# Seven-product pairs everywhere: five in every gate part and in the output group of a one-layer attention trunk

## The chip, the core and the metric

One core of a Trainium2 chip runs the whole program. The metric is the device time in microseconds (us), the median of several runs. The engines are called PE (TensorE, matrix products), ACT (ScalarE), DVE (VectorE), POOL (GpSimd) and SP (SyncE, which here issues the transfers).

## The reference

One layer of a streaming encoder over 256 positions of width 2048, all in float32. Cut to what matters here:

```
h = rmsnorm(x)                                   # (256, 2048)
(qa..zc, ga, gb, gc) = split(h @ w_in)           # ga, gb, gc: (256, 2048) each
ya, yb, yc = three attention branches * silu(z)  # (256, 1024) each
merged = sigmoid(ga) * (ya @ w_pa) + sigmoid(gb) * (yb @ w_pb) + sigmoid(gc) * (yc @ w_pc)
x = x + merged @ w_o                             # w_o: (2048, 2048)
out = rmsnorm(x, final_g)
```

The three attention branches (window, sparse top-k, chunked) run ahead of the part that is changed.

## The kernel before

**Precision.** Every float32 operand is split in two parts, a rounded one and the rest. Each weight piece (128 partitions, up to 1024 columns) comes by DMA into a ring `raw` of six slots; ACT writes its rounded part `w_hi` (`hi`, L606), DVE the rest `w_lo` as a difference (`lo`, L847), both into rings of six pieces. A product of float32 blocks is then three matmuls: high with high, high with low, low with high, each 128 x 128 against 128 x 512.

**Chunks and pieces.** The work is a fixed list of chunks, each a run of pieces with a global number g. Each engine has its own program, written out over g in order. ACT and DVE prepare piece g + 4 in their step g (`FAR` is 4). ACT may write the ring slot of piece g only when PE has used piece g - 6 (semaphore `used`). PE begins a piece when its `w_lo` is there (`lo_ready`). For each branch b the list has: gate part G(b,0), two projection chunks P, G(b,1), two P. The end of the list is `o(0,0)` (eight pieces, output columns 0 to 511), the output group G(3,0) (output columns 512 to 1535) and `o(0,3)` (eight pieces, columns 1536 to 2047).

**Groups.** A G chunk multiplies 256 x 2048 by 2048 x 1024 as eight pairs of blocks. A plain pair takes 8 products: two pieces "h" of 4 products. A pair "S" takes 7 products, by sums of blocks, in four pieces with 2, 1, 2 and 2 products ("11 22", "21 12", "U1 U3", "U2 U4"). The first, second and last two are 1024, 512 and 1024 columns wide; the U pieces are not loaded, DVE forms them as sums of loaded blocks in `usum` (`sum_13`, L1049, 128x1024; `sum_24`, L1059 and L1061, 128x512 each), in its steps six and five ahead of the U1 U3 piece. The sums of the left operand (`h_sum`, split as `s_hi` and `s_lo`) are formed once for the three gates, and once more for the output group from `merged`, by DVE (`h_add` L1070, `h_combine` L1079 to L1085), ACT (`sums_hi` L704) and DVE (`sums_lo` L1092). In the second forming `NS_OUT` says how many pairs they are made for.

**Before**, all gate parts but the first have five S pairs (`hShShShShSh`, 59 products), G(0,0) has four (60 products) and the output group has three (`hhShhShhShhhh`, 61 products, 22 pieces). Product number 2, the first one in an "11 22" piece, goes to PSUM bank 2. In the output group banks 2 and 3 still hold the result of `o(0,0)`, so PE waits before the first "11 22" for `residual()` (L1149: bank plus x into `out_rows`, two instructions on DVE):

```
if n in (2, 3) and j == uses[0] and b == 3:
    pe.wait_ge(sum_ready, NT)
```

In `o(0,3)` the last six pieces are held in the ring: PE does row block t = 0 of all of them first, then t = 1. The tail of each row block is on the path to the end: DVE adds x in two halves (L1346), ACT squares each half (L826), DVE forms the mean in two steps (L1350, L1354), POOL takes the power (L594), DVE and ACT scale (L1360, L1362, L831), and the rows are stored by eight transfers of 256 KB.

Of the kernel before, what the change touches and what calls it, by code (L numbers as in the profile page):

```python
# [10 lines left out]
ACT = mybir.ActivationFunctionType  # L11

P = 128
SEQ, D = 256, 2048
NT = SEQ // P
# [5 lines left out]
CH = 512  # L21
# [8 lines left out]


NS = 5
NS_OUT = 3


def branch(b):
# [3 lines left out]

def group_pieces(b, u):

    order = "hhShhShhShhhh" if b == 3 else FIRST_ORDER if (b, u) == (0, 0) else "hShShShShSh"
    n = order.count("S")
    pieces, summed, plain = [], 0, 0
    for k in order:
        if k == "S":
            pieces += [(part, summed) for part in ("11 22", "21 12", "U1 U3", "U2 U4")]
            summed += 1
        else:  # L50
            pieces.append((("p 11 22", "p 21 12")[plain % 2], n + plain // 2))
            plain += 1
    return pieces


FIRST_ORDER = "hShhShhShhSh"
BANK = (0, 6, 2, 3, 5, 4, 1, 7)


# [83 lines left out]
OUT_SUMS = FIRST[AT["G", 3, 0]]  # L143
# [56 lines left out]
def hybrid_trunk(nc, x, x_t, w_s, bias, ckv_g, sink, final_g, out):  # L200
# [3 lines left out]
    with ExitStack() as ctx:  # L204
# [35 lines left out]
        ssq_o = sb("ssq_o", [P, NT, 5])  # L240
# [260 lines left out]
        @block.sync  # L501
        def _(sp):
            def load(g):

                if g not in RAW_OF:
                    return
                d = RAW_OF[g]
                n = 1024 if g in PART else width(g)
                if d >= RAWS:
                    last = LOADED[d - RAWS]  # L510
                    sp.wait_ge(lo_ready, last + 1)
                    if last in PART and PART[last][2] in ("11 22", "21 12"):
                        sp.wait_ge(u_sum, 2 * sum(k <= last + 2 for k in SUMS))
                sp.dma_start(raw[:, d % RAWS, 0:n], w_s[d, :, 0:n]).then_inc(raw_in[d % RAWS], 16)

            def load_bias(p):

                wait(sp, biased, 4 * (p - 1))
                sp.dma_start(bias_t[:, p % 2, :, :], bias[p].rearrange("p (h n) -> p h n", h=2)
                             ).then_inc(bias_in[p % 2], 16)  # L520

            bias_at = {FIRST[AT["q", 0, 2]]: 0, FIRST[AT["q", 0, 3]]: 1}
            for p in range(2, NPAIR):
                bias_at[SLOT_G[2 * (p // 2) - 3] + 6 + p % 2] = p

            for j in range(8):
                if j > 0:
                    sp.dma_start(x_cols(2 * j, 2), x_t[:, 16 + 2 * SEQ * j:16 + 2 * SEQ * (j + 1)]
                                 ).then_inc(xT_in[j], 16)
                if j < 2:  # L530
                    sp.dma_start(raw[:, j, 0:KW], w_s[j, :, 0:KW]).then_inc(raw_half[j], 16)
                    sp.dma_start(raw[:, j, KW:2 * KW], w_s[j, :, KW:2 * KW]).then_inc(raw_in[j], 16)
                else:
                    load(j)
            sp.dma_start(ckvg, ckv_g.to_broadcast([P, LAT])).then_inc(ckvg_in, 16)
            sp.dma_start(sinks[:, 0:16], sink.to_broadcast([P, 16])).then_inc(sink_in, 16)
            for g in range(8, NPIECE):
                load(g)
                if g in (10, 11):
                    sp.dma_start(x_rows[:, g - 10, :], x_v[:, g - 10, :]).then_inc(x_in[g - 10], 16)  # L540
                if g in bias_at:
                    load_bias(bias_at[g])
                if g == FIRST[AT["P", 2, 1]]:
                    sp.wait_ge(yT_lo, 6)
                    sp.dma_start(x_res, x_v).then_inc(res_in, 16)
                    sp.wait_ge(used, END["P", 1, 3])
                    sp.dma_start(fin_g, final_g.rearrange("(a n) -> a n", a=1).to_broadcast([P, D])
                                 ).then_inc(fing_in, 16)
            for t in range(NT):
                for u, scaled, by_scalar in ((2, 1, 1), (0, 2, 1), (1, 2, 2), (3, 3, 2)):  # L550
                    cols = slice(CH * u, CH * (u + 1))
                    if t == 0 or u in (0, 2):
                        sp.wait_ge(normed, 3 * t + scaled)
                        sp.wait_ge(by_act, 2 * t + by_scalar)
                        sp.dma_start(out_v[:, t, cols], x_res[:, t, cols]).then_inc(stored, 16)
            sp.wait_ge(stored, 16 * 8)
# [42 lines left out]
        def _(sc):  # L599
# [220 lines left out]
                    tanh_chunk(c)  # L820

            for t in range(NT):
                for half in range(2):
                    sc.wait_ge(sum_ready, NT * (3 + t) + half + 1)
                    part = slice(CH * 3 + SEQ * half, CH * 3 + SEQ * (half + 1))
                    nc.scalar.activation(merged_v[:, t, part], out_rows[t][:, part], ACT.Square,  # L826
                                         accum_out=ssq_o[:, t, 3 + half:4 + half]).then_inc(sq_ready, 1)
                sc.wait_ge(gained, 3 + t)
                sc.wait_ge(rstd_ready, 3 + t)
                for cols in (slice(1280, 1536), slice(512, 1024)):  # L830
                    nc.scalar.activation(x_res[:, t, cols], x_res[:, t, cols], ACT.Copy, scale=rstd[:, 2, t:t + 1]  # L831
                                         ).then_inc(by_act, 1)
            sc.wait_ge(by_act, 4)
            sc.dma_start(out_v[:, 1, CH:2 * CH], x_res[:, 1, CH:2 * CH]).then_inc(stored, 16)
            sc.wait_ge(normed, 6)
            sc.dma_start(out_v[:, 1, 3 * CH:4 * CH], x_res[:, 1, 3 * CH:4 * CH]).then_inc(stored, 16)


        @block.vector
        def _(ve):  # L840
# [222 lines left out]
            def h_add(k, again=0):  # L1063

                ve.wait_ge(used, END["P", 2, 3] if again else END["uv", 0, 1])
                if again:
                    ve.wait_ge(mT_lo, 6)
                m = NS_OUT if again else NS
                n = slice(8 * k, 8 * k + m)
                nc.vector.tensor_tensor(h_sum[:, 0:m, k, :, :].rearrange("p n t s -> p n (t s)"),  # L1070
                                        h_hi[:, n, :].bitcast(F32), h_lo[:, n, :].bitcast(F32), ALU.add
                                        ).then_inc(h_summed, 1)
# [51 lines left out]
            def add_x(t):  # L1124

                ve.wait_ge(g_comb, 4 * sums_of(LAST_O))
                nc.vector.tensor_tensor(out_rows[t][:, middle], out_rows[t][:, middle], x_res[:, t, middle], ALU.add
                                        ).then_inc(x_added, 1)
# [14 lines left out]
            def residual():  # L1143

                c = AT["o", 0, 0]
                ve.wait_ge(used, FIRST[c + 1])
                ve.wait_ge(res_in, 16)
                for t in range(NT):
                    nc.vector.tensor_tensor(out_rows[t][:, 0:CH], bank[base(c) + t][:, :], x_res[:, t, 0:CH], ALU.add  # L1149
                                            ).then_inc(sum_ready, 1)  # L1150
# [25 lines left out]
            for c, (kind, b, u) in enumerate(CHUNKS):  # L1176
                for j in range(PIECES[c]):
# [53 lines left out]
                    if kind == "q" and b == 0:  # L1231
# [16 lines left out]
                        if n == 9:  # L1248
# [1 line left out]
                            ve.wait_ge(mask_ready, 2)  # L1250
                            nc.vector.scalar_tensor_tensor(work[:, :], work[:, :], IH ** -0.5, causal[:, :],
                                                           ALU.mult, ALU.add).then_inc(idx_score, 1)
                    if g == OUT_SUMS:
                        residual()
                    if g == OUT_SUMS + 6:
                        gain_first()
                    if g - OUT_SUMS in (20, 21):
                        add_x(g - OUT_SUMS - 20)
                    if c == LAST_O:
                        if j in (0, 5):  # L1260
                            finish_out(j // 5)
                        if j == 1:
                            gain_out(0)
                    if g == OUT + 3:
                        h_add(0, 1)
# [33 lines left out]
                        sum_24(g + FAR + 1)  # L1299
                    if g == GATES + 1:  # L1300
                        silu_product(c - 1)
                    if (kind, b, u) == ("P", 2, 3) and j >= 1:
                        transpose_lo(2 * j - 2)
                        transpose_lo(2 * j - 1)
# [28 lines left out]
            for t in range(NT):  # L1333
# [10 lines left out]
                for half in range(2):  # L1344
# [1 line left out]
                    nc.vector.tensor_tensor(out_rows[t][:, part], bank[base(c) + t][:, SEQ * half:SEQ * (half + 1)],  # L1346
                                            x_res[:, t, part], ALU.add).then_inc(sum_ready, 1)
                ve.wait_ge(part_mean, 2 * t + 1)
                ve.wait_ge(sq_ready, 5 + 2 * t)
                nc.vector.tensor_scalar(mean_h[:, t:t + 1], ssq_o[:, t, 3:4], 1.0 / D, mean_f[:, t:t + 1],  # L1350
                                        ALU.mult, ALU.add).then_inc(part_mean, 1)
                ve.wait_ge(part_mean, 2 * t + 2)
                ve.wait_ge(sq_ready, 6 + 2 * t)
                nc.vector.tensor_scalar(mean_sq[:, 2, t:t + 1], ssq_o[:, t, 4:5], 1.0 / D, mean_h[:, t:t + 1],  # L1354
                                        ALU.mult, ALU.add).then_inc(mean_ready, 1)
                ve.wait_ge(rstd_ready, 3 + t)
                ve.wait_ge(gained, 3 + t)
# [427 lines left out]
```

## Time and profile before

| what | value |
|---|---|
| median of 3 runs | 943.88 us (943.62 to 944.23) |
| the profiled execution | 943.62 us, of which the span in the trace is 941.8 us |
| PE busy | 932.4 us, 99% |
| DVE busy | 768.5 us, 82%; in the last third of the span near 90% and more |
| ACT busy | 534.8 us, 57% |
| granted TensorE clock | 0.998 of full |

The span begins with the first instruction of the trace and ends with the last landing. The chain of work that ended last is PE for 97% of the span.

### The profile page before, as it was taken

The numbers are of one execution on the slowest core, as the hardware profiler recorded it, in microseconds if no ns is written. First come the engines' busy times: TensorE is split into PE (matmuls) and PEld (weight loads), VectorE is DVE, ScalarE is ACT, GpSimd is POOL, SyncE is SP. The second block draws the span as 40 slices with busy tenths as digits, with TensorE's granted clock in tenths as the row PEclk, the third lists the DMA queues.
The fourth block names the chain that finished last, engine by engine and source line by source line (L and its number), as shares of the span: only waits on it lengthen the run. The fifth ranks groups of instructions, "written<-read, shape, count | busy, mean of one in ns | idle before, by whom it ended". The sixth has DMA issues, their size and how long they took to land.

```text
span 941.8 us, 13760 instructions
## 1 busy us (share of the span) xinstructions
PE 932.4 (99%) x5066; PEld 793.9 (84%) x5066; DVE 768.5 (82%) x1312; ACT 534.8 (57%) x916; POOL 25.1 (3%) x34
## 2 busy tenths in 40 slices
PE   9999999999999999999999999999999999999996
PEld 8888888888888888888888888888888888888885
DVE  6585765777756777889998899899998999988993
ACT  7663544456536565667755556465564564754552
POOL 0020000000011110000000000000000000000000
PEclk9999999999999999999999999999999999999999
DMA  8954753566567775556557557456565694674552
GB/s 330 363 182 139 257 154 131 212 221 231 184 179 224 224 224 191 190 191 212 180 181 243 179 187 249 164 205 204 195 226 179 201 370 166 222 246 136 179 179 89
DMA packets 57074, 193.52 MB, mean 205 GB/s; under 512 B 6448, under 2 KB 9392, under 8 KB 56368
## 3 DMA queue, kind: packets, MB, share of 16 engines
q1 hardware_dynamic: 54128, 188.71, 57.5%
q0 software_dynamic: 2304, 3.15, 1.9%
q8 instruction: 40, 0.66, 0.3%
q10 hardware_dynamic: 576, 0.79, 0.2%
q14 instruction: 26, 0.21, 0.1%
HBM read 187.38 MB, written 2.10 MB: 201 GB/s over the span
## 4 chain that ended last, share of the span: by engine, by line
PE 97%; issue 1%; DMA 1%; DVE 1%; ACT 0%; POOLq 0%; POOL 0%; DVEq 0%; SPq 0%; ACTq 0%
PE bank L1436 23%; PE bank L1446 12%; PE bank L1488 10%; PE bank L1487 10%; PE bank L1486 10%; PE bank L1412 8%; PE bank L1413 8%; PE bank L1411 8%; PE bank L1421 2%; PE bank L1373 2%; PE bank L1547 1%; PE bank L1577 1%; DMA raw<-in_w_s_dram 1%; PE bank L1570 0%; PE bank L1601 0%
## 5 line engine op out<-in xcount | busy, mean ns | idle before, releaser
L847 DVE TENSOR_TENSOR w_lo<-raw,w_hi 128x1024 fp32r<-128x1024 f32 (+2 forms) x328 | 369.1, 1154 | 45.7 <-ACT w_hi L606 44.6
L606 ACT ACTIVATE w_hi<-raw 128x1024 fp32r<-128x1024 f32 (+2 forms) x328 | 317.5, 1002 | 64.9 <-PE bank L1488 25.3
L1436 PE MATMUL bank<-hT,w_hi 128*128 128x512 f32 x976 | 236.5, 392 | 0.2 <-DVE big L948 0.2
L1436 PEld LDWEIGHTS bank<-hT,w_hi 128*128 128x128 f32 x976 | 178.4, 188 | 34.8 <-DVE big L948 0.4
L1446 PE MATMUL bank<-hT,w_lo 128*128 128x256 f32 x976 | 132.1, 284 | 0.0
L1446 PEld LDWEIGHTS bank<-hT,w_lo 128*128 128x128 f32 x976 | 126.4, 191 | 6.6 <-issue 0.9
L606 ACT ACTIVATE w_hi<-usum 128x1024 fp32r<-128x1024 f32 x64 | 68.1, 1064 | 101.2 <-DVE usum L1049 68.3
L1486 PE MATMUL bank<-w_hi,hT 128*128 128x512 f32 x288 | 112.0, 389 | 0.0
L1487 PE MATMUL bank<-w_lo,hT 128*128 128x512 f32 x288 | 112.0, 389 | 0.0
L1488 PE MATMUL bank<-w_hi,hT 128*128 128x512 f32 x288 | 112.0, 389 | 0.0
L847 DVE TENSOR_TENSOR w_lo<-usum,w_hi 128x1024 fp32r<-128x1024 f32 x64 | 78.0, 1222 | 3.6 <-ACT w_hi L606 3.6
L1411 PE MATMUL bank<-w_hi,ybuf 128*128 128x512 f32 x200 | 78.2, 391 | 0.0
L1412 PE MATMUL bank<-w_lo,ybuf 128*128 128x512 f32 x200 | 77.8, 389 | 0.0
L659 ACT ACTIVATE gate<-bank 128x256 f32<-128x256 f32 x69 | 22.7, 382 | 96.6 <-PE bank L1436 88.0
L1487 PEld LDWEIGHTS bank<-w_lo,hT 128*128 128x128 f32 x288 | 54.1, 188 | 11.2
L1486 PEld LDWEIGHTS bank<-w_hi,hT 128*128 128x128 f32 x288 | 54.1, 188 | 11.2
L1488 PEld LDWEIGHTS bank<-w_hi,hT 128*128 128x128 f32 x288 | 54.1, 188 | 11.2
L1413 PE MATMUL bank<-w_hi,ybuf 128*128 128x512 f32 x136 | 52.9, 389 | 0.0
L1413 PE MATMUL bank<-w_hi,hT 128*128 128x512 f32 x128 | 49.8, 389 | 0.0
L1486 PE MATMUL bank<-w_hi,s_hi 128*128 128x512 f32 x128 | 49.8, 389 | 0.0
L1487 PE MATMUL bank<-w_lo,s_hi 128*128 128x512 f32 x128 | 49.8, 389 | 0.0
L1488 PE MATMUL bank<-w_hi,s_lo 128*128 128x512 f32 x128 | 49.8, 389 | 0.0
(211 smaller groups left out, 1117.2 us busy)
## 6 DMA issues: line engine op xcount, KB each, us to landing
raw<-in_w_s_dram SPq DMA_DIRECT2D x314, 512.0 KB, 4.4
bias_t<-in_bias_dram SPq DMA_DIRECT2D x24, 384.0 KB, 3.2
bias_t<-chosen POOLq DMA_DIRECT2D x16, 192.0 KB, 6.8
raw<-in_w_s_dram SPq DMA_DIRECT2D x6, 456.0 KB, 7.5
merged<-in_x_dram SPq DMA_DIRECT2D x2, 1024.0 KB, 12.8
raw<-in_w_s_dram SPq DMA_DIRECT2D x8, 256.0 KB, 3.2
big<-in_x_dram SPq DMA_DIRECT2D x1, 2048.0 KB, 9.7
big<-in_x_t_dram SPq DMA_DIRECT2D x7, 256.0 KB, 6.7
```

The lines of the kernel that those rows point to most:

```text
L606: nc.scalar.activation(halves(g)[0], source(g), ACT.Copy).then_inc(hi_ready, 1)
L659: nc.scalar.activation(gate[:, n % 2, SEQ:CH] if KINDS[c] != "iq" else gate[:, n // 2, SEQ * (n % 2):SEQ * (n % 2 + 1)], bank[base(c) + n] ...
L847: nc.vector.tensor_tensor(low, source(g), high.bitcast(F32), ALU.subtract).then_inc(lo_ready, 1)
L1373: return nc.tensor.transpose(dst, src, ident[0:n, 0:n])
L1411: mm(acc, xh, wh[:, e, :], start=kt == 0, stop=False)
L1412: mm(acc, xh, wl[:, e, :], start=False, stop=False)
L1413: ins = mm(acc, xl, wh[:, e, :], start=False, stop=kt == n_kt - 1)
L1436: ins = mm(bank[base(c) + n][:, :], wh[:, e, n * P:(n + 1) * P], hl_t[:, n_kt * j + e, :, :], start=j == 0 and e == 0, stop=last and e == ...
L1446: ins = mm(bank[base(c) + n][:, 0:SEQ], wl[:, e, n * P:(n + 1) * P], hl_t[:, n_kt * j + e, 0, :], start=False, stop=last and e == n_kt - 1)
L1486: mm(acc, left[0], wh, start=start, stop=False)
L1487: mm(acc, left[0], wl, start=False, stop=False)
L1488: return mm(acc, left[1], wh, start=False, stop=stop)
```

## The change

- G(0,0) and the output group get the order of the other gate parts, five S pairs. The output group goes from 22 to 26 pieces, G(0,0) from 24 to 26. `NS_OUT` goes from 3 to 5, and with it the width of the second forming of the sums (h_add 768 to 1280 columns, h_combine 384 to 640, the second s_hi and s_lo part 512 to 1536).
- `residual()` moves from DVE's step `OUT_SUMS` (first piece of the output group) to the end of the step before it.
- `add_x` (L1127, output columns 512 to 1535 plus x, one instruction for each row block) moves from the last two steps of the output group into `o(0,3)`: steps 0 and 3. `finish_out(0)` goes from step 0 to 1, `gain_out(0)` from 1 to 2.
- In the tail, ACT squares the first half alone; DVE squares and sums the second half with one `tensor_tensor_reduce` that also adds the mean so far. ACT issues one output transfer instead of two, SP seven instead of six.

```
-NS_OUT = 3
+NS_OUT = 5
...
-    order = "hhShhShhShhhh" if b == 3 else FIRST_ORDER if (b, u) == (0, 0) else "hShShShShSh"
+    order = "hShShShShSh"
...
-                    if t == 0 or u in (0, 2):
+                    if t == 0 or u != 1:
                         sp.wait_ge(normed, 3 * t + scaled)
                         sp.wait_ge(by_act, 2 * t + by_scalar)
...
             for t in range(NT):
-                for half in range(2):
-                    sc.wait_ge(sum_ready, NT * (3 + t) + half + 1)
-                    part = slice(CH * 3 + SEQ * half, CH * 3 + SEQ * (half + 1))
-                    nc.scalar.activation(merged_v[:, t, part], out_rows[t][:, part], ACT.Square,
-                                         accum_out=ssq_o[:, t, 3 + half:4 + half]).then_inc(sq_ready, 1)
+                sc.wait_ge(sum_ready, NT * (3 + t) + 1)
+                part = slice(CH * 3, CH * 3 + SEQ)
+                nc.scalar.activation(merged_v[:, t, part], out_rows[t][:, part], ACT.Square,
+                                     accum_out=ssq_o[:, t, 3:4]).then_inc(sq_ready, 1)
...
-            sc.wait_ge(normed, 6)
-            sc.dma_start(out_v[:, 1, 3 * CH:4 * CH], x_res[:, 1, 3 * CH:4 * CH]).then_inc(stored, 16)
...
-                    ve.wait_ge(mT_lo, 6)
+                    ve.wait_ge(mT_lo, 6 + k)
...
-                    if g == OUT_SUMS:
-                        residual()
                     if g == OUT_SUMS + 6:
                         gain_first()
-                    if g - OUT_SUMS in (20, 21):
-                        add_x(g - OUT_SUMS - 20)
                     if c == LAST_O:
-                        if j in (0, 5):
+                        if j in (0, 3):
+                            add_x(j // 3)
+                        if j in (1, 5):
                             finish_out(j // 5)
-                        if j == 1:
+                        if j == 2:
                             gain_out(0)
...
+                    if g == OUT_SUMS - 1:
+                        residual()
...
-                ve.wait_ge(sq_ready, 5 + 2 * t)
-                nc.vector.tensor_scalar(mean_h[:, t:t + 1], ssq_o[:, t, 3:4], 1.0 / D, mean_f[:, t:t + 1],
-                                        ALU.mult, ALU.add).then_inc(part_mean, 1)
+                ve.wait_ge(sum_ready, NT * (3 + t) + 2)
+                part = slice(CH * 3 + SEQ, CH * 4)
+                nc.vector.tensor_tensor_reduce(
+                    out=merged_v[:, t, part], in0=out_rows[t][:, part], in1=out_rows[t][:, part], scale=1.0 / D,
+                    scalar=mean_f[:, t:t + 1], op0=ALU.mult, op1=ALU.add, accum_out=mean_h[:, t:t + 1]
+                ).then_inc(part_mean, 1)
                 ve.wait_ge(part_mean, 2 * t + 2)
-                ve.wait_ge(sq_ready, 6 + 2 * t)
-                nc.vector.tensor_scalar(mean_sq[:, 2, t:t + 1], ssq_o[:, t, 4:5], 1.0 / D, mean_h[:, t:t + 1],
+                ve.wait_ge(sq_ready, 5 + t)
+                nc.vector.tensor_scalar(mean_sq[:, 2, t:t + 1], ssq_o[:, t, 3:4], 1.0 / D, mean_h[:, t:t + 1],
                                         ALU.mult, ALU.add).then_inc(mean_ready, 1)
```

## Rows read from the trace of the kernel before

**Rows 1.** The page: busy time of PE, and the granted clock in 40 slices.

```profile
PE 932.4 (99%) x5066; PEld 793.9 (84%) x5066; DVE 768.5 (82%) x1312; ACT 534.8 (57%) x916; POOL 25.1 (3%) x34
...
PEclk9999999999999999999999999999999999999999
```

**Rows 2.** The waits of PE, whole span: total us, times, longest.

```profile
PE bank L1601 <- DVE hT L1162: 1.4, 1, 1.4
PE bank L1436 <- DVE big L948: 0.2, 1, 0.2
```

**Rows 3.** Timeline of PE (start us, us): the output group's first matmuls, the next chunk's first.

```profile
870.71 0.39 PE L1486 MATMUL bank<-w_hi,hT 128*128 128x512 f32 x1
870.94 0.39 PE L1487 MATMUL bank<-w_lo,hT 128*128 128x512 f32 x1
...
912.19 0.39 PE L1411 MATMUL bank<-w_hi,hT 128*128 128x512 f32 x1
```

**Rows 4.** Timeline of DVE, one "S, h" of gate part G(2,1).

```profile
797.45 1.22 DVE L1049 TENSOR_TENSOR usum<-raw 128x1024 f32<-128x1024 f32 x1
798.58 0.69 DVE L847 TENSOR_TENSOR w_lo<-raw,w_hi 128x512 fp32r<-128x512 f32 x1
799.18 0.69 DVE L1059 TENSOR_TENSOR usum<-usum,raw 128x512 f32<-128x512 f32 x1
799.91 0.69 DVE L1061 TENSOR_TENSOR usum<-usum,raw 128x512 f32<-128x512 f32 x1
800.52 2.44 DVE L847 TENSOR_TENSOR w_lo<-usum,w_hi 128x1024 fp32r<-128x1024 f32 x2
802.87 2.35 DVE L847 TENSOR_TENSOR w_lo<-raw,w_hi 128x1024 fp32r<-128x1024 f32 x2
805.14 1.22 DVE L1049 TENSOR_TENSOR usum<-raw 128x1024 f32<-128x1024 f32 x1
```

**Rows 5.** Timeline of DVE from the second forming of sums to `residual()`.

```profile
857.35 0.95 DVE L1070 TENSOR_TENSOR h_sum<-hT 128x768 f32<-128x768 f32 x1
...
862.37 0.56 DVE L1085 TENSOR_TENSOR h_sum<-h_sum 128x384 f32<-128x384 f32 x1
865.01 1.22 DVE L847 TENSOR_TENSOR w_lo<-raw,w_hi 128x1024 fp32r<-128x1024 f32 x1 [2.08 <-ACT w_hi L606]
...
873.22 0.68 DVE L1149 TENSOR_TENSOR big<-bank,big 128x512 f32<-128x512 f32 x1
```

**Rows 6.** Timeline of ACT in the same stretch.

```profile
862.96 1.06 ACT L704 ACTIVATE s_hi<-h_sum 128x1024 fp32r<-128x1024 f32 x1 [4.53 <-DVE h_sum L1085]
863.93 1.04 ACT L606 ACTIVATE w_hi<-raw 128x1024 fp32r<-128x1024 f32 x1
```

**Rows 7.** Timeline of DVE: the first forming of sums, at the full widths.

```profile
396.46 1.48 DVE L1070 TENSOR_TENSOR h_sum<-hT 128x1280 f32<-128x1280 f32 x1
...
414.94 0.82 DVE L1079 TENSOR_TENSOR h_sum<-h_sum 128x640 f32<-128x640 f32 x1
...
439.23 2.89 DVE L1092 TENSOR_TENSOR s_lo<-h_sum,s_hi 128x1024 fp32r<-128x1024 f32 x2
```

**Rows 8.** Timeline of PE and DVE at the start of G(0,0).

```profile
473.33 0.39 PE L1486 MATMUL bank<-w_hi,hT 128*128 128x512 f32 x1
...
478.98 2.35 DVE L847 TENSOR_TENSOR w_lo<-raw,w_hi 128x1024 fp32r<-128x1024 f32 x2
```

**Rows 9.** Timeline of DVE and ACT, the tail of row block 1 up to the last issue.

```profile
934.15 0.76 DVE L1346 TENSOR_TENSOR rows<-bank,big 128x256 f32<-128x256 f32 x2 [2.90 <-PE bank L1413]
...
934.61 0.42 ACT L826 ACTIVATE merged<-rows 128x256 f32<-128x256 f32 x1 [4.97 <-DVE rows L1346]
...
935.62 0.21 DVE L1354 TENSOR_SCALAR mean_sq<-ssq_o,mean_h 128x1 f32<-128x1 f32 x1 [0.19 <-ACT merged L826]
...
938.11 0.47 ACTq L836 DMA_DIRECT2D out_dram<-big  x1
```

**Rows 10.** Line L873, DVE's reducing operation: ns min/median/max, first and last start.

```profile
L873 DVE CUSTOM_DVE_ANT_0 scores<-bank,bias_t x96: 283/289/425, 155.7 to 455.8; 128x128 f32<-128x128 f32 x64, 128x256 f32<-128x256 f32 x32
```

**Rows 11.** Timeline of PE: eight 128x512 matmuls at the start, after an idle stretch.

```profile
1.45 3.78 PE L1601 MATMUL bank<-hT 128*128 128x512 f32 x8 [1.45 <-DVE hT L1162]
```

More of the change, by code:

```diff
@@ L53, in group_pieces @@
     return pieces
-FIRST_ORDER = "hShhShhShhSh"
 BANK = (0, 6, 2, 3, 5, 4, 1, 7)
```

## The prediction, made before the kernel was run

> **What bounds the kernel now.** I read the page first. PE is busy 99% of the span at the full granted clock [rows 1], and the list of its waits has two small entries, 1.4 us at the very start and 0.2 us early on [rows 2]. From the first gate part to the last matmul PE waits for nothing. So time is matmuls times their spacing: 0.227 us from one 128x512 matmul to the next, and 61 products of three matmuls between 870.71 and 912.19, which is 41.48 us or 0.680 us a product [rows 3].
>
> The share of DVE is the second thing to see. In a gate part with five S pairs, one "S, h" takes DVE 805.14 - 797.45 = 7.69 us with no idle time [rows 4], and PE 11 x 0.680 = 7.48 us. DVE loses 0.21 us on PE with each such pair; it lives on a lead of up to four pieces which it brings into the group. The `w_lo` of the third U1 U3 piece is done there at 800.52 + 1.17 = 801.7 [rows 4]. PE begins that piece at 803.2, counted back from 870.71: `o(0,0)` and the two P chunks are 16 pieces of 12 matmuls, 43.5 us, with four groups of transposes among them, some 3.5 us, and the gate part has 30 products from that piece to its end, 20.4 us. The lead is down to 1.5 us there. It is enough, but DVE is a bound just under PE's.
>
> **The change, part by part.** Times are in the time of the span before; all after G(0,0) come 0.68 us earlier, which is added at the end.
>
> *Products.* One less in G(0,0), two less in the output group: 3 x 0.680 = -2.04 us. It is all gain only where DVE keeps up.
>
> *DVE in G(0,0).* The second S now begins one piece earlier. PE starts the group at 473.33, and DVE's step for piece 6, the second "11 22", begins at 478.98 [rows 8]. After a `w_lo` of 1.14 us comes `sum_13` at 480.12, and the U1 U3 `w_lo` is done 800.52 + 1.17 - 797.45 = 4.24 later [rows 4], at 484.36. PE needs it after 18 products (4, 7, 4, then 2 and 1), at 473.33 + 12.24 = 485.57. Lead 1.2 us, then 0.21 less at each of the three that follow: 0.6 us at the last. No stall. ACT's share is hidden under this. If it fails it costs the difference, tenths of a us. I cost it at 0, with 0 and +0.5 as bounds (one more instruction of 1.14 us in DVE's queue, less the lead of 0.6).
>
> *The second forming of the sums.* It is now as wide as the first. Durations at full width [rows 7] instead of those of before [rows 5]: h_add 1.48 for 0.95, combine 0.82 for 0.56, and s_lo for 1536 columns 1.67 (the two of 439.23 take 2.80 to the next start, less 1.13 for the first) for 0.6. In order from 857.35: h_add until the next start 1.41, `w_lo` 1.14, h_add 1.49 with its wait, combines 3 x 0.85 + 0.82: ended at 864.8, where before it was 862.37 + 0.56 = 862.93 [rows 5]. ACT's s_hi is queued ahead of the next `w_hi` (0.97 from one start to the other, then 1.04 [rows 6]), so `w_hi` of piece 1 of the output group ends at 866.85 and DVE can go on at 866.87, not at 865.01. DVE idles 2.1 us before that, as before [rows 5], and can't use it.
>
> *DVE from there to `residual()`.* The first S is piece 1 now, no longer piece 2, so its sums come a step earlier, ahead of `residual()`. In program order: `w_lo` piece 1 (1.14), s_lo first (1.13), `sum_13` (1.13), `w_lo` piece 2, 512 wide (0.61), s_lo second (1.67), `sum_24` (0.72 + 0.61), `w_lo` piece 3 (1.14), `residual()` (0.60 + 0.68). The sum is 9.43, the end 876.3. Moving it one step earlier puts it behind the same queue; it only takes one 1.14 us `w_lo` out from in front.
>
> *What PE does.* The first "11 22" comes after one h piece, at 870.71 + 2.72 = 873.43 (before: after two, at 876.15, with `residual()` over at 873.82 + 0.68 = 874.5; 1.65 us to spare). Its first product goes to bank 2 and waits for `residual()`. So PE stands 876.33 - 873.43 = **2.9 us**. Behind that instruction everything of PE is queued. Bounds: the result of `o(0,0)` is there at 870.7, and two DVE instructions are 1.3 us, so with DVE free the stall is 0. At the other end, one more `w_lo` in the queue makes it 4.0.
>
> *Does the stall come on top of DVE's lag?* No, it replaces it. After `residual()` DVE's next `sum_13` is at 879.65 and, with `gain_first` (1.2 us) in between, the third at 888.56; from there 7.69 us a pair. The `w_lo` of the U1 U3 pieces at 13, 18 and 23 are done at 892.8, 900.5 and 908.2. PE after the stall needs them at 893.3, 900.8 and 908.3. It just fits, with 0.1 us left. Without the stall PE would want the last at 905.4 and wait 2.8 us there all the same. Two bounds, the bank and DVE's throughput, give nearly the same. On top of it 0 to +0.3.
>
> *The end of DVE's queue.* `combine`, then `o(0,3)` with two `add_x` and a gain in its steps. The group ends at 876.33 + 55 x 0.680 = 913.73. DVE's `w_lo` of piece 7 of `o(0,3)` comes at 925.8, PE wants it at 925.97: another 0.2 us lead. That is because DVE comes out of the group with no lead and add_x (1.14 us each) now stands in `o(0,3)`. `finish_out(1)` is over at 928, 0.6 us after PE's row block 0; that delays the tail of block 0, which has until PE's end at 935.6 and needs to 933.8. The tail of block 0 is hidden so. `g_copied`, which PE awaits before `o(0,3)`, is done as in the gate parts a us before. +0.1 taken for these thin leads, bounds 0 and +1.1 (one add_x).
>
> *The tail.* Before, from the first add at 934.15 to the last mean step at 935.62 [rows 9] two ACT squares follow each other. Now ACT's one ends at about 935.12 (934.61 and 0.51), DVE's reducing operation starts at 934.93 and takes, by the nearest row, 0.425 (128x256 [rows 10]) and a read of the sum behind it, some 0.1, to 935.45: -0.15. Bounds -0.4 (as for 128 columns) and +0.3 (twice as long). The last transfer, issued by ACT at 938.11 behind another, goes to SP, which issues it when `normed` is 6, 0.1 us earlier: -0.05, bounds -0.3 and +0.3. Together -0.2.
>
> *At nothing:* the wait for `mT_lo` 7 instead of 6 (both transposes are done a step before), ACT's wider s_hi and more U pieces (ACT is free about 40% of the group), the loads (three fewer in flight per time, none new).
>
> **Sum:** -2.04 + 2.9 + 0.1 - 0.2 = +0.75. On the profiled execution's 943.62 this is 944.4, on the median of 943.88 it is 944.6. I predict **944.6**.
>
> **Rivals.**
> 1. *No stall, products are gain* (faster). DVE's queue is shorter than I count, or bank 2 is free in time. It needs `residual()` and later w_lo pieces 2.5 us sooner. Against it: each term has a row. For it: the 2.1 us of DVE's idle time before 865.01 is ACT's doing, and may shrink. -2.04 - 0.2: 941.6.
> 2. *The clock falls* (slower). PE has not stood since the first microseconds. Eight matmuls after an idle stretch took 3.78 us [rows 11], which less a drain of 0.2 is some 0.44 each, twice the 0.227; eight such would cost 1.7 us. Decides if the stall is long enough to lower the granted clock. 944.6 + 1.7 = 946.3. The trace has no idle stretch of this length in its middle, so the rows leave it open. The Trainium skill (TensorE: Matmul & The Clock Gate, Part 1: The HAM clock gate) says that an idle array falls back to 1.2 GHz and needs sustained work to come back; by that rule this stall is a candidate, and the trace agrees with it only for the start of the program.
> 3. *DVE's thin leads break* (no change to slower). The leads of 0.6, 0.1 and 0.2 us are smaller than the spread of my steps; a late DVE start at several of them adds up to 1.5 us: 945.4 to 946.1.
> 4. *The tail is a loss*: reducing operation and SP's queue at their upper bounds, +0.6: 945.4.
>
> **How the numbers follow.** Chances: forecast 0.60 (own range 943.9 to 945.3), rival 1 0.15, rival 2 0.09, rival 3 0.12, rival 4 0.04. The range goes from rival 1 to rival 2: 941.6 to 946.3. A measurement tells this kernel from no change at about 0.2%, or 1.9 us: 942.0 to 945.8. Faster is rival 1, 0.15. Slower is rival 2 and some of the rest, 0.17. Same is 0.68.
>
> **What would show it.** In the waits of PE: a new entry, L1486 waiting for DVE L1149, once, 2.9 us, one h piece into the output group, and the group lasting about 43.0 us instead of 41.48. G(0,0) at 59 x 0.680 = 40.1 us without idle time. DVE near 100% busy from there on. The granted clock 1.0 throughout; a dip in the slice near 875 is rival 2. In the tail, the mean step ending 0.15 us sooner after the last matmul. The prediction is wrong if PE has no wait in the output group (then 941.6), if it waits over 4 us, or if waits for L847 appear in the gate parts, whose orders were not meant to change.

## The result, and the profile after

| | before | changed |
|---|---|---|
| median | 943.27 us (15 runs, 942.98 to 944.64) | 945.98 us (15 runs, 944.52 to 947.43) |
| ratio of the two | | 1.0023, interval 1.0016 to 1.0031 |
| span of the profiled execution | 941.8 us | 944.5 us |

The changed kernel is slower by 0.23%, some 2.2 us by the ratio. Its executions do not lie around one time. Sorted, seven take 944.52 to 945.22 (the middle one 944.79) and eight 945.98 to 947.43 (the middle near 946.2), with nothing between. The median falls in the upper group by one execution: with one fewer there it would have been 945.22. The forecast, 944.6, describes the lower group and rival 2, 946.3, the upper.

The TensorE clock granted on average over an execution is on record for all 15. It is 0.998 of full in each of the seven lower ones and 0.996 or 0.997 in each of the eight upper ones. The step is small, since the low stretch shown below is short beside 945 us, and other kernels here reach 0.997 without a second group of times, so this supports the split and does not prove it.

The profiled execution is of the upper group. First the waits of PE, to be held against [rows 2]:

```profile
PE bank L1485 <- DVE rows L1145: 2.9, 1, 2.9
PE bank L1600 <- DVE hT L1158: 1.4, 1, 1.4
PE bank L1435 <- DVE big L944: 0.2, 1, 0.2
```

One new entry: the first product of an "11 22" waits for `residual()`. (L1485 to L1487 are the three matmuls L1486 to L1488 of before, L1145 is L1149, L843 is L847.) Its place, in the timeline of PE (start us, duration us):

```profile
870.04 0.39 PE L1485 MATMUL bank<-w_hi,hT 128*128 128x512 f32 x1
...
872.54 0.39 PE L1487 MATMUL bank<-w_hi,hT 128*128 128x512 f32 x1
875.80 0.47 PE L1485 MATMUL bank<-w_hi,hT 128*128 128x512 f32 x1 [2.88 <-DVE rows L1145]
876.11 0.39 PE L1486 MATMUL bank<-w_lo,hT 128*128 128x512 f32 x1
...
876.82 0.63 PE L1486 MATMUL bank<-w_lo,s_hi 128*128 128x512 f32 x1
877.25 0.63 PE L1487 MATMUL bank<-w_hi,s_lo 128*128 128x512 f32 x1
877.67 0.63 PE L1485 MATMUL bank<-w_hi,hT 128*128 128x512 f32 x1
...
880.20 0.40 PE L1485 MATMUL bank<-w_hi,s_hi 128*128 128x512 f32 x1
880.44 0.40 PE L1486 MATMUL bank<-w_lo,s_hi 128*128 128x512 f32 x1
...
914.93 0.39 PE L1410 MATMUL bank<-w_hi,hT 128*128 128x512 f32 x1
```

Twelve matmuls into the group PE stands for 2.88 us. It starts again near the spacing of before, and a microsecond later the matmuls are 0.43 us apart for 3.4 us, then 0.23 again. The windows over this stretch (us, busy time of PE, its weight loads, DVE, ACT, POOL; then the granted clock) have it as a clock at about half, that is at the lower of its two levels, 1.2 GHz, for most of the third window:

```profile
868.00:872.00 4.00, 4.00 (x19) 3.33 (x18) 4.00 (x5) 1.15 (x2) 0.00 (x0) 1.00 0.00 0
872.00:876.00 4.00, 1.12 (x6) 0.65 (x5) 3.97 (x6) 2.65 (x3) 0.00 (x0) 1.00 0.39 126
876.00:880.40 4.40, 4.40 (x13) 3.49 (x13) 4.40 (x5) 2.34 (x7) 0.00 (x0) 0.61 0.63 232
880.40:884.00 3.60, 3.60 (x17) 2.94 (x16) 3.56 (x5) 2.74 (x3) 0.00 (x0) 1.00 0.25 56
```

Note "PE 4.40 busy" in the third: busy time does not show a slow clock, the count does (13 matmuls where the window before the wait has 19 in less time). The page's 40 slices show only 9s, since a slice is 23.6 us.

The group lasts 914.93 - 870.04 = 44.89 us, where [rows 3] have 41.48. Of it 59 x 0.680 = 40.12 is work at full clock and 2.88 the wait. The other 1.89 is mostly the clock: from start to start the stand costs 3.03 and not 2.88 (872.54 to 875.80 less one spacing of 0.227), the next spacing 0.08 more, and some 1.65 are left for the clock. The end of the group is 2.74 us later than before, and the span 2.7 us longer.

DVE, in the stretch that answers to [rows 5]:

```profile
856.68 1.49 DVE L1066 TENSOR_TENSOR h_sum<-hT 128x1280 f32<-128x1280 f32 x1
...
866.22 1.23 DVE L843 TENSOR_TENSOR w_lo<-raw,w_hi 128x1024 fp32r<-128x1024 f32 x1 [2.07 <-ACT w_hi L605]
867.37 1.22 DVE L1088 TENSOR_TENSOR s_lo<-h_sum,s_hi 128x1024 fp32r<-128x1024 f32 x1
868.50 1.22 DVE L1045 TENSOR_TENSOR usum<-raw 128x1024 f32<-128x1024 f32 x1
869.64 0.68 DVE L843 TENSOR_TENSOR w_lo<-raw,w_hi 128x512 fp32r<-128x512 f32 x1
870.24 1.75 DVE L1088 TENSOR_TENSOR s_lo<-h_sum,s_hi 128x1536 fp32r<-128x1536 f32 x1
871.91 0.68 DVE L1055 TENSOR_TENSOR usum<-usum,raw 128x512 f32<-128x512 f32 x1
872.63 0.69 DVE L1057 TENSOR_TENSOR usum<-usum,raw 128x512 f32<-128x512 f32 x1
873.24 1.22 DVE L843 TENSOR_TENSOR w_lo<-usum,w_hi 128x1024 fp32r<-128x1024 f32 x1
874.37 0.68 DVE L1145 TENSOR_TENSOR big<-bank,big 128x512 f32<-128x512 f32 x1
874.97 0.68 DVE L1145 TENSOR_TENSOR rows<-bank,big 128x512 f32<-128x512 f32 x1
```

With the 0.68 us of G(0,0) taken off, the queue stands where the prediction put it. `residual()` ends at 875.65; the prediction's 876.3 less the 0.68 us of G(0,0) is 875.6.

### The profile page after: what moved, and what is told of

It is laid out like the page before. It is cut to its first block, busy times and chain, and to the rows that moved or that the text cites. A ratio compares the mean times of both kernels' runs of the same rounds, so it can differ in the third digit from the quotient of the medians.

```text
span 944.5 us, 13783 instructions
## 1 busy us (share of the span) xinstructions
PE 932.4 (99%) x5057; PEld 793.0 (84%) x5057; DVE 784.1 (83%) x1329; ACT 537.6 (57%) x918; POOL 25.1 (3%) x34
## 4 chain that ended last, share of the span: by engine, by line
PE 95%; issue 1%; DVE 1%; DMA 1%; ACT 0%; POOLq 0%; POOL 0%; DVEq 0%; SPq 0%; ACTq 0%
PE bank L1435 23%; PE bank L1445 12%; PE bank L1486 10%; PE bank L1485 10%; PE bank L1487 10%; PE bank L1411 7%; PE bank L1410 7%; PE bank L1412 7%; PE bank L1420 2%; PE bank L1372 2%; PE bank L1546 1%; PE bank L1576 1%; DMA raw<-in_w_s_dram 1%; PE bank L1569 0%; PE bank L1600 0%
## 5 line engine op out<-in xcount | busy, mean ns | idle before, releaser
L843 DVE TENSOR_TENSOR w_lo<-raw,w_hi 128x1024 fp32r<-128x1024 f32 (+2 forms) x328 | 366.9, 1148 | 38.1 <-ACT w_hi L605 37.5
L605 ACT ACTIVATE w_hi<-raw 128x1024 fp32r<-128x1024 f32 (+2 forms) x328 | 314.3, 996 | 51.4 <-PE bank L1412 21.7
L1435 PE MATMUL bank<-hT,w_hi 128*128 128x512 f32 x976 | 236.5, 392 | 0.2 <-DVE big L944 0.2
L1435 PEld LDWEIGHTS bank<-hT,w_hi 128*128 128x128 f32 x976 | 178.4, 188 | 34.8 <-DVE big L944 0.4
L605 ACT ACTIVATE w_hi<-usum 128x1024 fp32r<-128x1024 f32 x70 | 74.4, 1063 | 110.1 <-DVE usum L1045 75.7
L1485 PE MATMUL bank<-w_hi,hT 128*128 128x512 f32 x273 | 106.5, 390 | 2.9 <-DVE rows L1145 2.9
L1486 PE MATMUL bank<-w_lo,hT 128*128 128x512 f32 x273 | 106.4, 390 | 0.0
L1487 PE MATMUL bank<-w_hi,hT 128*128 128x512 f32 x273 | 106.4, 390 | 0.0
L843 DVE TENSOR_TENSOR w_lo<-usum,w_hi 128x1024 fp32r<-128x1024 f32 x70 | 85.3, 1222 | 2.4 <-ACT w_hi L605 2.3
L1485 PEld LDWEIGHTS bank<-w_hi,hT 128*128 128x128 f32 x273 | 51.4, 188 | 14.0 <-issue 3.3
L1487 PEld LDWEIGHTS bank<-w_hi,hT 128*128 128x128 f32 x273 | 51.4, 188 | 10.7
L1486 PEld LDWEIGHTS bank<-w_lo,hT 128*128 128x128 f32 x273 | 51.4, 188 | 10.6
L1486 PE MATMUL bank<-w_lo,s_hi 128*128 128x512 f32 x140 | 55.0, 393 | 0.0
L1487 PE MATMUL bank<-w_hi,s_lo 128*128 128x512 f32 x140 | 54.9, 392 | 0.0
L1485 PE MATMUL bank<-w_hi,s_hi 128*128 128x512 f32 x140 | 54.8, 391 | 0.0
L1412 PE MATMUL bank<-w_hi,hT 128*128 128x512 f32 x128 | 49.8, 389 | 0.0
```

The costliest lines, as they stand in the source:

```text
L605: nc.scalar.activation(halves(g)[0], source(g), ACT.Copy).then_inc(hi_ready, 1)
L843: nc.vector.tensor_tensor(low, source(g), high.bitcast(F32), ALU.subtract).then_inc(lo_ready, 1)
L1412: ins = mm(acc, xl, wh[:, e, :], start=False, stop=kt == n_kt - 1)
L1435: ins = mm(bank[base(c) + n][:, :], wh[:, e, n * P:(n + 1) * P], hl_t[:, n_kt * j + e, :, :], start=j == 0 and e == 0, stop=last and e == ...
L1485: mm(acc, left[0], wh, start=start, stop=False)
L1486: mm(acc, left[0], wl, start=False, stop=False)
```

## The experiments

All were timed beside the kernel before on the same chip; its median there was 943.58 us for the first four and 943.31 us for the last three.

**1. The output group as before, the rest changed.**

```
-NS_OUT = 5
+NS_OUT = 3
-    order = "hShShShShSh"
+    order = "hhShhShhShhhh" if b == 3 else "hShShShShSh"
...
     (residual, add_x, finish_out, gain_out at their old steps)
```

> Output group as before (three S pairs, NS_OUT 3, residual and add_x in their old places); five S pairs in G(0,0) and the new tail stay. Theory A (the loss is all in the output group: a 2.9 us wait of PE for residual, and in about half the executions a lowered clock behind it): no wait of PE past the start, 0.68 us gained in G(0,0) and some tenths in the tail, 0.8 to 0.9 us less than before, and no second cluster of times. Rival B (the two clusters of times, 1.4 us apart, come from elsewhere, the tail or G(0,0)): the times still spread over 1.4 us or more, and the kernel is not faster than before.

Measured: 942.75 us (11 runs, 942.22 to 943.00), 0.83 us less than before, ratio 0.9992 (0.9983 to 1.0001). PE has no wait past the start and there is no second group of times. So G(0,0) and the tail are harmless; both the loss and the two groups of times come from the output group or from the instructions that moved with it.

**2. The new tail alone** (experiment 1 with G(0,0) back at four S pairs).

```
+    order = "hhShhShhShhhh" if b == 3 else "hShhShhShhSh" if (b, u) == (0, 0) else "hShShShShSh"
```

> The kernel before with the new tail alone. Theory A: 0.0 to 0.3 us less than before (the mean step 0.15 us sooner after the last matmul). Rival B: slower than before by up to 0.6 us, if the reducing operation and SP's queue of seven transfers cost what their upper bounds say.

Measured: 943.50 us (943.05 to 943.65), ratio 0.9998 (0.9990 to 1.0007). The tail is worth nothing that can be measured, in either direction. By difference G(0,0) gives 0.75 us, its product 0.68; the intervals of the two ratios overlap, so it is the trace, 40.12 us for 59 products, that shows this gain.

**3. Two h pieces first, still five S pairs.**

```
-    order = "hShShShShSh"
+    order = "hhShShShSSh" if b == 3 else "hShShShShSh"
```

> The changed kernel with the output group in the order hhShShShSSh: still five S pairs, but two h pieces ahead of the first. PE comes to bank 2 2.7 us later, residual ends at the same point, so the wait of 2.9 us at the bank shrinks to some 0.1. Theory A (DVE's work in the group is a bound of its own, as large as the wait): PE waits for w_lo instead, in several places (the third, fourth and fifth U1 U3 piece, about 0.8, 0.2 and 1.8 us), the group lasts 43 us as in the changed kernel, and the time is 944.4 to 944.8, without executions near 946 if the pieces of the wait are too short to lower the clock. Rival B (the bank is the only cause): the group lasts 40.2 us and the time is 941.5 to 942.0.

Measured: 944.58 us (944.45 to 945.16), ratio 1.0012 (1.0003 to 1.0020), no execution near 946. The waits of PE:

```profile
PE bank L1485 <- DVE w_lo L843: 1.7, 2, 1.5
PE bank L1600 <- DVE hT L1158: 1.4, 1, 1.4
PE bank L1485 <- DVE rows L1145: 0.2, 1, 0.2
```

The wait at the bank is gone but for 0.2 us, and in its place PE waits for `w_lo`, the longest at the last U1 U3 piece. The timeline there, first PE, then DVE:

```profile
905.09 0.40 PE L1487 MATMUL bank<-w_hi,hT 128*128 128x512 f32 x1
906.97 0.51 PE L1485 MATMUL bank<-w_hi,s_hi 128*128 128x512 f32 x1 [1.48 <-DVE w_lo L843]
```

```profile
902.63 1.22 DVE L1045 TENSOR_TENSOR usum<-raw 128x1024 f32<-128x1024 f32 x1
903.76 0.69 DVE L843 TENSOR_TENSOR w_lo<-raw,w_hi 128x512 fp32r<-128x512 f32 x1
904.37 0.69 DVE L1055 TENSOR_TENSOR usum<-usum,raw 128x512 f32<-128x512 f32 x1
905.09 0.69 DVE L1057 TENSOR_TENSOR usum<-usum,raw 128x512 f32<-128x512 f32 x1
905.70 2.43 DVE L843 TENSOR_TENSOR w_lo<-usum,w_hi 128x1024 fp32r<-128x1024 f32 x2
```

DVE has no idle time between these rows. The last row is two instructions, and PE starts again when the first of them is done, 1.27 us after its start. The group lasts 43.30 us (869.37 to 912.67), 3.18 over its work. In the changed kernel wait and clock together are 4.77 over it, and 3.12 in experiment 4, where the clock stays up. Theory A stands: with the bank taken out of the way the products' gain still does not come, since DVE's lag is a bound as large. The wait list shows 1.9 of the 3.2 us; stands at two more pieces (0.38 and 0.11 us late at 892.72 and 900.75) and wider spacings after each stand make the rest.

**4. Work in place of the wait.** Twelve added matmuls into bank 0, unused at that point, whose result is overwritten, ahead of the wait.

```
+                        if n == 2:
+                            for k in range(12):
+                                mm(bank[0][:, :], h_hi[:, 0, 0:P], h_hi[:, 0:2, :], start=True, stop=True)
                         pe.wait_ge(sum_ready, NT)
```

> The changed kernel with 12 added matmuls of 128x512 into the unused bank 0 ahead of the wait for residual, 2.7 us of work whose result is overwritten. Theory A (the idle stretch lowers the granted clock in some executions, and that is the second cluster of times): PE's wait shrinks to 0.2 us, residual ends at the same point, and all executions take 944.5 to 945.0, so the median falls by about 1.3 us though work is added; granted clock 1.0 throughout. Rival B (the clock falls for another reason at this place, or the clusters are the chip's own): the times stay in two clusters, or each rises by the added work.

Measured: 945.06 us (944.28 to 945.43), ratio 1.0015 (1.0006 to 1.0024), no execution in the upper group. PE:

```profile
873.13 2.88 PE L1512 MATMUL bank<-hT 128*128 128x512 f32 x12
876.07 0.50 PE L1485 MATMUL bank<-w_hi,hT 128*128 128x512 f32 x1
```

The windows of the same two stretches as in the changed kernel:

```profile
872.00:876.00 4.00, 4.00 (x18) 3.00 (x16) 3.96 (x7) 2.29 (x3) 0.00 (x0) 1.00 0.31 89
876.00:880.40 4.40, 4.34 (x20) 3.56 (x20) 4.40 (x5) 2.52 (x6) 0.00 (x0) 1.00 0.62 227
```

`residual()` gates the same product as before, PE is merely not idle, and the granted clock is 1.00 where it was 0.61. The group lasts 43.24 us (870.41 to 913.65) and not 44.89. With nothing saved and 2.7 us of work added, the median is 0.9 us lower than the changed kernel's (0.8 us by the ratios, whose intervals overlap). What decides is the groups: none of 11 executions at 945.98 or above, where the changed kernel has 8 of 15. That shows the idle stretch to be the cause of the lower clock and of the upper group of times. Its spread, 1.15 us, is wider than I had expected; part of it lies ahead of the group, which begins at 870.41 here, at 870.04 in the changed kernel and at 869.37 in experiments 1 and 3.

**5. Four S pairs in the output group.**

```
-NS_OUT = 5
+NS_OUT = 4
-    order = "hShShShShSh"
+    order = "hhShhShhShSh" if b == 3 else "hShShShShSh"
```

> The changed kernel with four S pairs in the output group (order hhShhShhShSh, NS_OUT 4), two h pieces ahead of the first. Theory A (what costs is DVE's work up to the bank and inside the group, and four pairs leave it enough lead): residual ends near 874.6 on the clock of the kernel before, PE comes for the bank at 876.15, no wait of PE in the group, 60 products; the time is 0.68 us below that of the kernel with three pairs (942.75), so 942.0 to 942.2. Rival B (the lead is already used up at four pairs): waits of PE for w_lo of 0.7 us or more eat the product, 942.7 or above.

Measured: 942.07 us (941.62 to 942.62), ratio 0.9986 (0.9977 to 0.9995). PE waits for nothing in the group and it lasts 40.80 us (869.83 to 910.63), which is 60 x 0.680 to the hundredth. `residual()` is over in time:

```profile
872.55 0.68 DVE L1145 TENSOR_TENSOR big<-bank,big 128x512 f32<-128x512 f32 x1
873.15 0.68 DVE L1145 TENSOR_TENSOR rows<-bank,big 128x512 f32<-128x512 f32 x1
```

PE comes for the bank after eight products, at 875.27. This version beats both kernels, the one before by 1.2 us and the changed one, by the two ratios, by some 3.5 us.

**6. `gain_first` out of the group** (experiment 3 with DVE's 1.2 us moved behind the last `w_lo`).

```
-                    if g == OUT_SUMS + 6:
-                        gain_first()
...
                         if j == 2:
                             gain_out(0)
+                        if j == 6:
+                            gain_first()
```

> The kernel with five S pairs and two h pieces first, with gain_first (two instructions, 1.2 us on DVE) moved from the output group to step 6 of o(0,3), behind the last w_lo. Theory A (the group is bound by DVE's sum of work): PE's waits for w_lo, 1.7 us in all there, shrink by 1.2 us to 0.5, and the time falls from 944.58 to 943.3 to 943.6, if the tail of row block 0 still ends ahead of PE's last matmul. Rival B (single late pieces, not the sum, make the waits): the waits and the time stay within 0.3 us.

Measured: 943.61 us (943.10 to 944.39), ratio 1.0002 (0.9994 to 1.0011), 0.97 us below experiment 3 and at the upper edge of what I expected. The group lasts 42.07 us (869.18 to 911.25), 1.23 us less than there, which is what DVE was relieved of, to a few hundredths. The waits in the list shrink by only 0.6, to 1.1 us and not to the 0.5 expected; the late start at the third U1 U3 piece (0.38 us in experiment 3, of which the list has 0.2) is gone, and that at the last is 0.4 us shorter. The PE waits:

```profile
PE bank L1485 <- DVE w_lo L843: 1.1, 1, 1.1
PE bank L1485 <- DVE rows L1145: 0.2, 1, 0.2
```

It is DVE's lag that bounds five pairs, and taking work off DVE shortens it one for one. 1.9 us over PE's work remain. The lag is not all work: ahead of the group's first `w_lo` DVE itself idles 2.07 us for `w_hi`, which ACT makes only after `s_hi` (the row at 866.22 of the changed kernel; the same 2.07 stand in experiments 3 and 6). No run took that wait away, so whether another order on ACT would do as well as less work on DVE is open.

**7. `residual()` a step later, as before the change.**

```
-                    if g == OUT_SUMS - 1:
-                        residual()
+                    if g == OUT_SUMS:
+                        residual()
```

> The changed kernel with residual back in the step of the first piece of the output group, behind one more w_lo. Theory A (each DVE instruction ahead of residual is paid by PE, and a long enough stand lowers the clock): PE's wait grows from 2.9 to 4.0 us; by DVE's own sum the end of the group moves by less than that or as much, since the w_lo has to be made anyway; with the clock at half after it in every execution, not in half of them, the time is 946.5 to 947.5 in one cluster. Rival B (the clock does not depend on the length of the wait): two clusters 1.4 us apart, 945.5 and 947, in about equal parts.

Measured: 947.81 us (5 runs, 947.67 to 948.32), ratio 1.0049 (1.0036 to 1.0061). One group of times, above the range that I gave.

```profile
PE bank L1485 <- DVE rows L1145: 4.1, 1, 4.1
```

```profile
876.00:880.00 4.00, 3.00 (x9) 2.42 (x10) 4.00 (x5) 0.97 (x3) 0.00 (x0) 0.72 0.60 221
880.00:884.00 4.00, 4.00 (x17) 3.22 (x16) 3.88 (x6) 3.45 (x7) 0.00 (x0) 0.85 0.36 100
```

The group lasts 46.08 us (870.04 to 916.12): 40.12 of work, 4.07 of wait, and the same 1.89 of clock and restart. The step that the change moved `residual()` by is worth the 1.2 us that the group is shorter with it. All five executions lie at least 0.24 us above the slowest of the changed kernel. Only the profiled one shows where its clock fell; that it fell in all five is read from their times. Their average clocks, 0.995 to 0.997, fit this, where the kernel before has 0.997 to 0.999. Five are few: at the odds of the changed kernel, 8 in 15, all five would fall about once in 23 times, so that a longer stand lowers the clock more often is likely and not shown.

## Why the prediction came out as it did

*What bounds the kernel, and the price of a product.* Right. PE at 0.680 us a product, with DVE just under it. The G chunks without a wait last their products: 40.80 us for 60 in experiment 5, and G(0,0) 513.46 - 473.34 = 40.12 for 59.

*DVE in G(0,0).* Right: no wait; its `sum_13` began at 480.13 (480.12 predicted) and experiments 1 and 2 give 0.75 us for it by the difference of their medians.

*The second forming, DVE's queue, PE's wait at the bank.* Right to a tenth: 2.88 us for 2.9. From start to start the stand and the restart cost 3.1.

*The wait replaces DVE's lag.* Right. After it PE waits for nothing more in the changed kernel. With the bank's wait taken away (experiment 3) all of it comes back, most of it as waits for `w_lo`: the group is 3.18 us over its work, against 3.12 with the bank's wait and the full clock (experiment 4); with 1.2 us less on DVE (experiment 6) 1.23 us go.

*The thin leads.* Cost 0.1 predicted. No wait for `w_lo` is in the changed kernel's list. Nothing broke.

*The tail.* The term was -0.2; experiment 2 has -0.08, not apart from 0. Of the -0.15 by the reducing operation -0.04 came. Before, the first add is at 934.15 and the last mean step at 935.62 [rows 9]; the answering rows of after are

```profile
936.89 0.76 DVE L1342 TENSOR_TENSOR rows<-bank,big 128x256 f32<-128x256 f32 x2 [2.95 <-PE bank L1412]
937.79 0.48 DVE L1347 CUSTOM_DVE_ANT_0 merged<-rows,mean_f 128x256 f32<-128x256 f32 x1
938.20 0.08 DVE L1347 DVE_READ_ACCUMULATOR2_ANT mean_h<- 128x1 f32 x1
938.32 0.21 DVE L1353 TENSOR_SCALAR mean_sq<-ssq_o,mean_h 128x1 f32<-128x1 f32 x1
```

so 1.43 us to the last mean step for 1.47. The operation begins 0.90 us after the first add, not 0.78, and takes 0.48, not 0.425.

*Rival 2, the clock.* This is where the forecast was weak. Its price was right: 1.7 us predicted, 44.89 - 43.24 = 1.65 measured between the output groups of the changed kernel and of experiment 4, 1.4 between the two groups of times (946.2 and 944.8). Its chance was not. I gave it 0.09 and it took 8 of 15 executions. The median, 945.98, is inside the whole range of 941.6 to 946.3 only because this rival set its upper end, and above the forecast's own 943.9 to 945.3; with 8 of 15 on one side, which group the median names is luck. The rise by 0.23% is past the 0.2% line to which I had given 0.17.

*The sum.* The forecast's +0.75 us would be 944.0 on the 943.27 of the larger sample; the lower group lies at 944.8, so even without the clock some 0.8 us are missing. The stand with its restart cost 3.1 where the sum has 2.9, and the tail gave 0.1 where it has 0.2; the 0.1 for thin leads was not needed. Another 0.2 lie outside the span of the trace: an execution takes 1.8 us more than its span in the kernel before, and 2.0 on average in the lower group, as in every experiment with five pairs in the output group. I can't say why. The remaining 0.4 I can't place; executions differ by more than that before G(0,0) begins (last section). In the profiled executions alone nothing is missing: the group begins 0.67 earlier, lasts 3.41 longer, and the span is 2.7 longer.

What was weak in the argument: the only stand in the trace of before is at its very start [rows 11], which tells the price and nothing on how long a stand it takes. I took the absence of a row for a reason to give it a small chance. With the price known and nothing on record against it, 0.09 was too sure; these runs put it near one in two for a stand of 2.9 us. The Trainium skill (TensorE: Matmul & The Clock Gate, Part 1: The HAM clock gate) says that an idle array falls back to 1.2 GHz. This case's traces agree in part: the clock fell after the stands of 2.9 and 4.1 us, but only about a microsecond after PE had started again. The same section of the Trainium skill says that the monitor runs free of the program, so that the same kernel has different numbers of slow matmuls at its start from run to run. That would fit 8 of 15 executions here, but no run shows the monitor itself.

## What to carry to other kernels

When the busiest engine is at 99%, removing its work pays only as far as the second engine. The check is a sum over the stage together with the lead at its start: 7.69 us of DVE to 7.48 of PE for each "S, h" said beforehand that five in a row live on the lead that they start with. In G(0,0) the lead was there and five pairs gave all their product. In the output group DVE has the second forming, `residual()` and `gain_first` to do besides: four pairs gave all their product there, and five made the group 1.8 us longer than three even with the bank's wait out of the way (43.30 against 41.48).

A wait of PE in dense work has to be priced with its clock: the stand and, by chance, some 1.7 us after it. Split into short stands the same lost time was cheaper (944.58 against 945.98), and so was the same stand filled with idle work.

If the executions of a kernel fall into two groups, its median tells little; sort the times, and look at the granted clock in windows of a few microseconds, which a slice of the page is too long to show.

## What the runs showed that I had not expected

- How often the granted clock fell, by the longest stand of PE in the middle of the run: none seen by the times for 1.5 us (11 executions) and 1.1 us (11), 8 of 15 for 2.9 us, all of 5 for 4.1 us, the last too few to show a trend. In the profiled executions it fell about a microsecond after PE had started again, and stayed at 1.2 GHz for some 3.4 us in both the 2.9 and the 4.1 us case, costing some 1.65 us in each.
- The start of the output group varies by more than a microsecond between profiled executions of kernels that are the same up to there (869.18 to 870.41). All of it is there already where G(0,0) begins (472.48 to 473.71); from there to the output group it is 396.70 or 396.71 us in every kernel with five pairs in G(0,0). The only wait of PE ahead of G(0,0) that some of these executions have and others have not is 0.2 to 0.3 us long (L1435 in the list of the changed kernel), too short to account for it. The variation is as large as the spread within a group of times, and is likely most of it; only the profiled executions show it.
